# Transformer block on eight cores: the rotary key's rotation and head scaling moved from GpSimd to VectorE

### Which function is being tuned?

```python
h = rms_norm(x, g_mix)
z = h @ w_in                       # q, k, v of A | c_q, c_kv, k_rope of B | gates
y_a = swa_sink_attention(...)      # window of 128, 8 heads of 64
y_b = mla_attention(...)           # below
m = sigmoid(gate_a) * (y_a @ w_branch_a) + sigmoid(gate_b) * (y_b @ w_branch_b)
x = x + m @ w_out
x = x + relu(rms_norm(x, g_mlp) @ w_ff1) ** 2 @ w_ff2

# keys of mla_attention: 8 heads, 64 + 32 columns
kv = (rms_norm(c_kv, g_ckv) @ w_ukv).reshape(Bn, S, 8, 64 + 64)
k_nope, v = kv[..., :64], kv[..., 64:]
k_r = jnp.broadcast_to(k_rope[:, :, None, :], (Bn, S, 8, 32))      # one for all heads
k = rms_norm(jnp.concatenate([k_nope, k_r], axis=-1), g_k)
k = jnp.concatenate([k[..., :64], rope(k[..., 64:], pos)], axis=-1)
# rope: [x1 * cos - x2 * sin, x2 * cos + x1 * sin]
```

### Which lines change?

The rotation of the rope key (`rotate_key`) goes from GpSimd to VectorE. Its three products take the factor `c_to_x` of the token along, as the scalar of a scalar_tensor_tensor, so the scaled head factors `kr_scale` and their buffer go. The product with the eight head scales (`key_rope`) goes to VectorE too, behind `key_scale`, with `k_scale` itself. GpSimd keeps the tables and the powers, and no longer waits for `kT_done` or the rotated key; `rope_tables_ready` and `c_to_x_ready` tell VectorE of the tables and of the factor.

```diff
--- before.py
+++ after.py
@@ -144,7 +144,6 @@
         k_ss = place("k_ss", [P, T, B_HEADS])
         k_ms = place("k_ms", [P, T, B_HEADS])
         k_scale = place("k_scale", [P, T, B_HEADS])
-        kr_scale = place("kr_scale", [P, T, B_HEADS])
         h_eps = place("h_eps", [HALO, 1])
         h_rstd = place("h_rstd", [HALO, 1])
         qk_ss = place("qk_ss", [P, A_HEADS + A_KV])
@@ -341,7 +340,10 @@
         z_copied = sem("z_copied")
         z_ss_ready = sem("z_ss_ready")
         c_scale_ready = sem("c_scale_ready")
+        rope_tables_ready = sem("rope_tables_ready")
+        c_to_x_ready = sem("c_to_x_ready")
         kr_ready = sem("kr_ready")
+        kr_products = sem("kr_products")
         ckvT_done = sem("ckvT_done")
         ckvT_hi_done = sem("ckvT_hi_done")
         ckvT_ready = sem("ckvT_ready")
@@ -597,7 +599,8 @@
                 pool.tensor_tensor(cos[:, :, lower], cos_t[:, first:last, :], g1, ALU.mult)
                 pool.tensor_tensor(cos[:, :, upper], cos_t[:, first:last, :], g2, ALU.mult)
                 pool.tensor_tensor(sin[:, :, lower], sin_t[:, first:last, :], minus_g2, ALU.mult)
-                then(pool.tensor_tensor(sin[:, :, upper], sin_t[:, first:last, :], g1, ALU.mult))
+                pool.tensor_tensor(sin[:, :, upper], sin_t[:, first:last, :], g1, ALU.mult).then_inc(rope_tables_ready, 1)
+                pool.wait_ge(rope_tables_ready, m + 1)
 
 
 
@@ -624,20 +627,10 @@
                 pool.tensor_scalar(r_ms[:, c], r_ss[:, c], 1.0 / QK, x_eps[:, c], ALU.mult, ALU.add)
                 power(cx_scale[:, n, :], cx_ms[:, n, :]).then_inc(c_scale_ready, 1)
                 pool.wait_ge(c_scale_ready, n + 1)
-                then(pool.tensor_scalar(c_to_x[:, c], c_ms, cx_scale[:, n, 0:1], cx_scale[:, n, 1:2], ALU.mult, ALU.mult))
+                pool.tensor_scalar(c_to_x[:, c], c_ms, cx_scale[:, n, 0:1], cx_scale[:, n, 1:2], ALU.mult, ALU.mult
+                                   ).then_inc(c_to_x_ready, 1)
+                pool.wait_ge(c_to_x_ready, n + 1)
                 then(pool.tensor_scalar(r_ms[:, c], r_ms[:, c], c_to_x[:, c], c_to_x[:, c], ALU.mult, ALU.mult))
-
-            def rotate_key(n):
-                pool.wait_ge(z_copied, n + 1)
-                if n >= 3:
-                    pool.wait_ge(k_rope_ready, n - 2)
-                kr = z_c[n % 3][:, KV_RANK:CR]
-                if n:
-                    pool.wait_ge(kr_ready, n)
-                pool.tensor_tensor(kr_tmp[:, 0, :], kr, cos_k[:, n, :], ALU.mult)
-                pool.tensor_tensor(kr_tmp[:, 1, lower], kr[:, upper], sin_k[:, n, lower], ALU.mult)
-                then(pool.tensor_tensor(kr_tmp[:, 1, upper], kr[:, lower], sin_k[:, n, upper], ALU.mult))
-                pool.tensor_tensor(kr_rot[:, n % 3, :], kr_tmp[:, 0, :], kr_tmp[:, 1, :], ALU.add).then_inc(kr_ready, 1)
 
             def key_scales(n):
 
@@ -645,15 +638,6 @@
                 pool.wait_ge(k_summed, n + 1)
                 then(pool.tensor_scalar(k_ms[:, n, :], k_ss[:, n, :], 1.0 / QK, r_ms[:, c], ALU.mult, ALU.add))
                 power(k_scale[:, n, :], k_ms[:, n, :]).then_inc(k_scale_ready, 1)
-                pool.wait_ge(k_scale_ready, n + 1)
-                then(pool.tensor_scalar(kr_scale[:, n, :], k_scale[:, n, :], c_to_x[:, c], None, ALU.mult))
-                pool.wait_ge(kr_ready, n + 1)
-                if n >= 2:
-                    pool.wait_ge(kT_done, n - 1)
-                pool.tensor_tensor(k_nat[n % 2][:, :, NOPE:QK],
-                                   spread(kr_rot[:, n % 3:n % 3 + 1, :], [P, B_HEADS, ROPE]),
-                                   spread(kr_scale[:, n, :].rearrange("p (h o) -> p h o", o=1), [P, B_HEADS, ROPE]),
-                                   ALU.mult).then_inc(k_rope_ready, 1)
 
             def query_scales():
 
@@ -665,8 +649,6 @@
                 power(qb_scale[:, :], qb_ss[:, :]).then_inc(qb_scale_ready, 1)
 
             token_scales(0)
-            for n in range(3):
-                rotate_key(n)
             key_scales(0)
             token_scales(1)
             for n in range(T - 1):
@@ -677,8 +659,6 @@
                     query_scales()
                 if n + 2 < T:
                     token_scales(n + 2)
-                if n + 3 < T:
-                    rotate_key(n + 3)
                 if n == 0:
                     own_token_scales()
 
@@ -1461,7 +1441,7 @@
             def rotate_query():
 
                 dve.wait_ge(qb_summed, 1)
-                dve.wait_ge(kr_ready, 1)
+                dve.wait_ge(rope_tables_ready, 2)
                 lower, upper = slice(0, RH), slice(RH, ROPE)
                 q = qb_nat[:, :, NOPE:QK]
 
@@ -1488,6 +1468,31 @@
                 dve.tensor_tensor(k, k,
                                   spread(k_scale[:, n, :].rearrange("p (h o) -> p h o", o=1), [P, B_HEADS, NOPE]), ALU.mult
                                   ).then_inc(k_scaled, 1)
+
+            def rotate_key(n):
+
+                dve.wait_ge(z_copied, n + 1)
+                dve.wait_ge(c_to_x_ready, n + 1)
+                if n == 0:
+                    dve.wait_ge(rope_tables_ready, 1)
+                kr, s = z_c[n % 3][:, KV_RANK:CR], c_to_x[:, n:n + 1]
+                lower, upper = slice(0, RH), slice(RH, ROPE)
+                for out, x, table in ((kr_tmp[:, 0, :], kr, cos_k[:, n, :]),
+                                      (kr_tmp[:, 1, lower], kr[:, upper], sin_k[:, n, lower]),
+                                      (kr_tmp[:, 1, upper], kr[:, lower], sin_k[:, n, upper])):
+                    dve.scalar_tensor_tensor(out=out, in0=x, scalar=s, in1=table, op0=ALU.mult, op1=ALU.mult
+                                             ).then_inc(kr_products, 1)
+                dve.wait_ge(kr_products, 3 * (n + 1))
+                dve.tensor_tensor(kr_rot[:, n % 3, :], kr_tmp[:, 0, :], kr_tmp[:, 1, :], ALU.add).then_inc(kr_ready, 1)
+
+            def key_rope(n):
+
+                dve.wait_ge(kr_ready, n + 1)
+                dve.wait_ge(k_scale_ready, n + 1)
+                dve.tensor_tensor(k_nat[n % 2][:, :, NOPE:QK],
+                                  spread(kr_rot[:, n % 3:n % 3 + 1, :], [P, B_HEADS, ROPE]),
+                                  spread(k_scale[:, n, :].rearrange("p (h o) -> p h o", o=1), [P, B_HEADS, ROPE]),
+                                  ALU.mult).then_inc(k_rope_ready, 1)
 
             def gate_bias(g):
                 c = slice(g * D, (g + 1) * D)
@@ -1527,10 +1532,12 @@
                                   ).then_inc(yA_ready, 1)
 
             v_read(0)
+            rotate_key(0)
             key_sum(0)
             split_lo(10)
             split_lo(11)
             key_scale(0)
+            key_rope(0)
             for n in range(T):
                 if n in (5, 7):
                     yA_read(n // 2 - 2)
@@ -1553,15 +1560,18 @@
                     gate_bias(0)
                 if n + 1 < T:
                     v_read(n + 1)
+                    rotate_key(n + 1)
                 if n == 6:
                     pt_halo_read(1)
                     key_scale(7)
+                    key_rope(7)
                     gate_bias(1)
                 second_split, *last_splits = other_splits if n < 6 else [None]
                 if second_split:
                     split_lo(second_split)
                 if n + 1 < T and n != 6:
                     key_scale(n + 1)
+                    key_rope(n + 1)
                 if n in (3, 5):
                     scores_a_bias(n // 2 - 1)
                 for u in last_splits:
```

### What does the profiler show before the change?

One profiled execution on the slowest core, in us unless ns is written; L12 is line 12 of the kernel. 1 busy time (PEld: TensorE's weight loads), 2 busy tenths in 40 slices (PEclk: granted clock), 3 DMA queues, 4 the chain that ended last, 5 costly groups with the idle time before them and its releaser, 6 DMA issues.

```text
span 285.1 us, 3770 instructions; the slowest of 8 cores (280.6 to 285.1 us)
## 1 busy us (share of the span) xinstructions
PE 259.3 (91%) x1300; PEld 214.0 (75%) x1300; DVE 212.4 (75%) x244; ACT 197.4 (69%) x287; POOL 107.4 (38%) x173
## 2 busy tenths in 40 slices
PE   6599895994998699999999997999998999999995
PEld 6587664784877588876999975878786878788883
DVE  1456963756396426859878599699899999999893
ACT  3285873795697914938766664778987988777770
POOL 3585988899888947400000012200202123000000
PEclk9799998898999958979999997999999999999999
DMA  7989999899729904719802477799999999999302
GB/s 155 312 275 343 300 286 354 237 271 325 228 73 298 285 13 143 223 52 288 314 12 76 148 197 251 238 271 331 337 327 348 343 326 298 336 339 329 155 0 74
DMA packets 19586, 67.79 MB, mean 238 GB/s; under 512 B 2504, under 2 KB 2890, under 8 KB 19438
## 3 DMA queue, kind: packets, MB, share of 16 engines
q1 hardware_dynamic: 19168, 67.43, 74.5%
q0 software_dynamic: 96, 0.12, 0.3%
q10 hardware_dynamic: 304, 0.01, 0.1%
HBM read 67.03 MB, written 0.52 MB: 237 GB/s over the span
## 4 chain that ended last, share of the span: by engine, by line
PE 52%; POOL 21%; DVE 9%; DMA 5%; issue 5%; SPq 3%; ACT 3%; POOLq 0%; DVEq 0%; ACTq 0%
PE PS L1011 32%; PE PS L1020 6%; DMA raw<-in_wq 5%; DVE w_lo L1362 5%; PE PS L1247 5%; PE PS L1231 4%; POOL k_scale L553 3%; ACT w_hi L711 2%; POOL kr_tmp L637 2%; POOL kr_scale L649 2%; DVE w_lo L1360 2%; POOL r_ms L624 1%; SPq L496 1%; PE PS L1129 1%; PE PS L1128 1%
## 5 line engine op out<-in xcount | busy, mean ns | idle before, releaser
L1362 DVE SCALAR_TENSOR_TENSOR w_lo<-raw,cols,w_hi 128x1024 fp32r<-128x1024 f32 (+1 forms) x57 | 74.5, 1341 | 8.4 <-ACT w_hi L711 8.2
L711 ACT ACTIVATE w_hi<-raw,cols 128x1024 fp32r<-128x1024 f32 (+2 forms) x58 | 64.5, 1131 | 15.3 <-PE PS L1011 5.1
L1360 DVE TENSOR_TENSOR w_lo<-raw,w_hi 128x1024 fp32r<-128x1024 f32 x46 | 58.9, 1302 | 3.8 <-ACT w_hi L711 1.3
L711 ACT ACTIVATE w_hi<-raw 128x1024 fp32r<-128x1024 f32 x48 | 50.3, 1059 | 13.9 <-PE PS L1011 13.9
L694 POOL TENSOR_TENSOR u_nat<-relu_u 128x1024 f32<-128x1024 f32 x4 | 9.3, 2322 | 52.4 <-ACT relu_u L977 52.4
L1039 PE MATMUL PS<-w_ckv,xT 128*128 128x160 f32 x128 | 23.8, 352 | 4.3 <-DMA xT<-in_x_all 2.9
L1039 PEld LDWEIGHTS PS<-w_ckv,xT 128*128 128x128 f32 x128 | 22.6, 234 | 4.7 <-issue 3.1
L687 POOL TENSOR_TENSOR w_lo<-raw,w_hi 128x1024 fp32r<-128x1024 f32 x2 | 4.9, 2429 | 53.9 <-ACT w_hi L711 53.9
L1011 PE MATMUL PS<-w_lo,x2T_hi 128*128 128x512 f32 x64 | 20.1, 396 | 1.4 <-DVE w_lo L1362 1.3
L1011 PE MATMUL PS<-w_hi,x2T_hi 128*128 128x512 f32 x64 | 20.2, 397 | 0.0
L1011 PE MATMUL PS<-w_lo,uT_hi 128*128 128x512 f32 x64 | 19.8, 391 | 0.0
(11 more groups left out here) (250 smaller groups left out, 567.2 us busy)
## 6 DMA issues: line engine op xcount, KB each, us to landing
raw<-in_w SPq DMA_DIRECT2D x64, 512.0 KB, 9.5
raw<-in_wg SPq DMA_DIRECT2D x16, 512.0 KB, 12.2
raw<-in_wq SPq DMA_DIRECT2D x8, 512.0 KB, 13.1
x_nat<-in_x_tokens SPq DMA_DIRECT2D x8, 512.0 KB, 10.8
raw<-in_wo SPq DMA_DIRECT2D x8, 512.0 KB, 9.1
xT<-in_x_all SPq DMA_DIRECT2D x7, 512.0 KB, 12.8
raw<-in_wa SPq DMA_DIRECT2D x4, 512.0 KB, 10.4
raw<-in_wb SPq DMA_DIRECT2D x4, 512.0 KB, 4.0
```

Of the source, the lines that this page charges most:

```text
L711: act.activation(w_hi[u % HI_RING][:, start:w], raw[s][:, start:w], ACT.Copy, scale=1.0 if g is None else g).then_inc(hi_done, 1)
L1360: dve.tensor_tensor(w_lo[s][:, 0:w], raw[s][:, 0:w], hi, ALU.subtract).then_inc(unit_ready, 1)
L1362: dve.scalar_tensor_tensor(out=w_lo[s][:, 0:w], in0=raw[s][:, 0:w], scalar=g, in1=hi, op0=ALU.mult, op1=ALU.subtract).then_inc(unit_ready, 1)
```

### How fast was the old version?

| what | value |
|---|---|
| median of 3 runs (lowest, highest) | 289.6 us (289.1, 289.77) |
| profiled execution, slowest core | span 285.1 us (cores: 280.6 to 285.1 us) |
| TensorE busy | 259.3 us, 91% |
| VectorE busy | 212.4 us, 75% |
| ScalarE busy | 197.4 us, 69% |
| GpSimd busy | 107.4 us, 38% |
| chain that ended last | PE 52%, POOL 21%, DVE 9%, DMA 5% |
| TensorE idle until the rope key's product on GpSimd (34 to 120 us) | 7.2 us in 3 waits |

### What was expected?

GpSimd was taken to bound key preparation, then TensorE: of 23 us off GpSimd at most 20 us could return, and VectorE's additions, waits and loads would leave 10 us, giving 279.6 us, range 273.5 to 286.0 us.

### Did it help?

New time over old: 0.9529, so faster.

| | before | after |
|---|---|---|
| median of 5 runs (lowest, highest) | 289.77 us (289.1, 290.51) | 276.15 us (274.92, 276.43) |
| ratio, 95% interval | | 0.9529 [0.9491, 0.9568] |
| span of core 2 in the profiled execution | 285.1 us | 273.4 us |
| span of the slowest core in it | 285.1 us (core 2) | 274.4 us (core 7) |
| last key transposes begin, median of the 8 cores (range) | 122.45 us (120.2 to 124.4) | 109.0 us (107.4 to 110.8) |

The change takes 13.6 us off. In the experiments' sessions many executions, also of the kernel before, had two or more cores at a granted clock of 0.80 to 0.91 and took 7 to 23 us longer than the fastest; so the experiments are read first by where the key stage ends on each core, a mark ahead of most of that, and by their fastest executions.

A forecast was written before the change was run, and what follows sets the result against it.

The forecast's parts named there:

- What bounds the stage: Key preparation until about 111 us: GpSimd sets the pace, busy 65.1 of 77 us; relieved, TensorE becomes the limit.
- The price on GpSimd: Per key tile, rotation (1.8 us) and scaled rope product with its scale (1.5 us) leave GpSimd: 3.3 us, 23 over seven tiles.
- The price on VectorE: Per key tile, VectorE takes three small products, an add, a 128x256 product and one wait: 1.5 us, some 11 in all.
- The ceiling: Most the key stage can win before TensorE limits: 11.9 us of its idle time plus 8.5 lost to clock, 20 us.
- The term that was mis-sized: In the key stage, VectorE's additions, its fixed-order waits and the loads should keep about half of 20 us, leaving 10 us.
- The loads: Key-stage loads already use 0.98 of the DMA engines in one period; named among what keeps about half the gain.
- Passing it on: After the key stage: what is won, 10 us, is kept to the end, as the whole later schedule moves forward.
- The other side: Key stage: VectorE, carrying 11 us more, delays weight splits and key scales, TensorE waits; about 291 us, chance of slower 0.05.

### Why was the prediction right, and which term was mis-sized?

**The main cause.** GpSimd's in-order stream set the pace of the key stage, and the change took instructions of 24.2 us off it, which left its busy time in the stage 20.0 us shorter. The proof is the kernel that makes the whole change and fills GpSimd with as much work that nobody reads: its last key transposes began at 123.4 us on the median core, against 122.45 before and 109.0 with the change. By the same mark the rotation alone brings 8.8 us, the product alone 2.7, both together 9.9 (122.45 - 112.55), and folding the norm factor into the rotation's products the last 3.55.

**What bounds the stage.** The prediction took GpSimd to be the limit until about 111 us and TensorE the next one. The first holds: GpSimd was busy for 65.1 of the 77 us from 34 to 111 us, VectorE's waits for the head scales fell from 15.6 us to 2.3, and GpSimd now waits more itself, 9.4 us for VectorE's sums and 6.1 us for ScalarE, against 6.6 and 0.8 before. The second holds too: TensorE is busy for 72.4 of the 76.8 us up to the last key transposes.

**The price on GpSimd.** It was put at 3.3 us a tile, 23 us over seven tiles; the trace gives 24.2 us over eight, 3.0 a tile. GpSimd's busy time fell by less, by 20.0 us, because some of the instructions left on it took longer than before; the prediction left that out.

**The price on VectorE.** It was put at 1.5 us a tile, some 11 us in all, and is 1.2, or 9.7.

**The ceiling.** It was put at 20 us, 11.9 of TensorE's idle time and 8.5 lost to the clock, from 34 to 111 us. Both parts came back in part: 7.5 us of idle time and 5.9 us of clock, each counted up to the last key transposes. Before, the clock was 0.56 from 100 to 111 us, so 1.2 GHz for most of that time and not 2.4, right behind 2.6 us in which TensorE waited; after, that stretch shows 0.94. The wait, before:

```profile
99.81 0.66 PE L1128 MATMUL PS<-kva_own,pt_own 128*128 128x64 f32 x2 [2.56 <-DVE pt_halo L1517]
```

**The term that was mis-sized** is what the ceiling loses to VectorE's added work and to the loads. It was set at half, leaving 10 us; 13.6 us came (276.15 us measured, 279.6 forecast), two thirds of the ceiling. VectorE's part of the loss is small: with the rope key left out on every engine, the last key transposes began only 1.45 us earlier than with the change, and TensorE idled as long. The half had no row behind it. VectorE had 31 us of idle time in the 77 us, half of which ended with GpSimd's head scales, so the new work mostly filled time in which it would have waited.

**The loads** do hold the start of the stage. After, ScalarE waits 5.2 us for units of the gate weights, and the chain of waits, from 33 us on, shows it:

```profile
33.31 16.86 DMA raw<-in_wg
...
51.25 1.13 ACT x_nat L697 x2
52.38 0.78 ACT kT L736
```

TensorE idles behind that, 1.9 us at 52 to 54 us. What more a faster load would give was not tried.

**Passing it on.** The prediction said that later stages keep what is won. The key stage ended 13.45 us earlier on the median core, and from there to the end core 0 takes 160.5 us before and 160.6 after. The other cores of the profiled execution give some of it back: the median core takes 160.55 us before and 163.1 after, core 7 160.1 and 165.3, at a granted clock of 0.98 before and 0.92 to 0.96 after. An earlier start as such doesn't cause that: with the rotation alone moved the median core takes 159.65 us, without the rope key 159.75, at 0.98 to 1.00. Why the clock was lower with the change was not found. So the step held for the schedule and not for the clock, and that the measured 13.6 us equal what the key stage won owes something to chance.

**The other side**, 291 us with VectorE's splits late, did not come about: between 34 and 120 us TensorE's matmuls wait 0.9 us for `w_lo`, its weight loads 2.1 us.

### What carries over to other kernels?

Find the engine whose queue runs dry least in a stage, and count its instructions, not only those on which another engine is seen to wait: the product on which TensorE waited 7.2 us was worth 2.7 us, the rotation, for which no other engine was seen to wait, 8.8 us. To tell occupancy from a late signal, keep the signals and fill the engine with the same work into unread buffers. And take as the price of work moved to another engine what it adds beyond the time that this engine already spends waiting for the one relieved: here at most 1.45 us for 9.7 us of work.

### What did the runs show of the hardware that was not expected?

**On small shapes VectorE is faster than GpSimd by less than on large ones.** With the rotation moved as plain products, one of 128x32 takes 0.18 us on VectorE and one of 128x16 0.17 us:

```profile
L1491 DVE TENSOR_TENSOR kr_tmp<-z_c,cos_k 128x32 f32<-128x32 f32 x8 | 1.4, 181 | 0.0
L1491 DVE TENSOR_TENSOR kr_tmp<-z_c,sin_k 128x16 f32<-128x16 f32 x16 | 2.1, 171 | 0.0
```

GpSimd takes 0.25 and 0.22 us where no split of VectorE meets it, 1.3 to 1.4 times as much. With the factor as a scalar VectorE takes 0.24 and 0.23 us, nearly what GpSimd takes for the plain product. At 128x256 it is 0.42 us on VectorE and 0.61 on GpSimd, a factor of 1.5, and at 128x1024, in the kernel before:

```profile
L687 POOL TENSOR_TENSOR w_lo<-raw,w_hi 128x1024 fp32r<-128x1024 f32 x2 | 4.9, 2429 | 53.9 <-ACT w_hi L711 53.9
L1360 DVE TENSOR_TENSOR w_lo<-raw,w_hi 128x1024 fp32r<-128x1024 f32 x46 | 58.9, 1302 | 3.8 <-ACT w_hi L711 1.3
```

The Trainium skill, GPSIMD Engine Reference, section 4.1 Engine selection, puts GpSimd at about half of VectorE's speed for elementwise work with two inputs; the rows come near that at 128x1024 (a factor of 1.9), and the factor shrinks with the shape.

**A short GpSimd instruction that meets one of VectorE's weight splits lasts until the split ends.** Before, the first product of a rotation took 1.11 us in place of 0.25, and it ends about 0.1 us behind the split, at 95.7 us:

```profile
94.28 1.27 DVE L1362 SCALAR_TENSOR_TENSOR w_lo<-raw,cols,w_hi 128x1024 fp32r<-128x1024 f32 x1
94.56 1.11 POOL L637 TENSOR_TENSOR kr_tmp<-z_c,cos_k 128x32 f32<-128x32 f32 x1
```

After, with no rotation on GpSimd, another instruction is hit in the same way, `r_ms` with 1.42 us in place of 0.34:

```profile
73.47 1.42 POOL L633 TENSOR_SCALAR r_ms<-r_ms,c_to_x 128x1 f32<-128x1 f32 x1
73.56 1.28 DVE L1342 SCALAR_TENSOR_TENSOR w_lo<-raw,cols,w_hi 128x1024 fp32r<-128x1024 f32 x1
```

So part of what looked like the rotation's cost, 0.86 us of the 1.8 us in the tile that the prediction read, was a block, and the change moves such blocks in part to other instructions: the mean of `c_to_x` rose from 341 to 568 ns, that of `r_ms` (the second instruction on it) from 341 to 476 ns. The splits themselves keep their 1.28 us. The Trainium skill, SBUF — State Buffer, section Who interferes with whom, says that a VectorE instruction with two SBUF inputs and a GpSimd instruction that reads SBUF contend for one shared interface, and that the order of issue decides which of them blocks. The first pair of rows agrees, GpSimd's instruction starting 0.28 us behind the split; in the second GpSimd's record starts 0.09 us ahead of the split's, and yet it is the one that lasts. That the block is the cause here was argued from the rows, not isolated by a run.
